# Up projection of a hybrid decoder layer as seven products of quadrants for each pair of blocks

### What is the reference?

```python
    for l in range(DEPTH):
        ...
        x = x + mix @ w_o[l]
        h2 = rms_norm(x, ln2_g[l])
        x = x + jnp.square(jax.nn.relu(h2 @ w_up[l])) @ w_down[l]
    return x
```

### Which lines change?

Blocks 4 to 31 of the up projection become 14 pairs. In a pair the output is cut by block and by half of the tokens, the width into two halves, and the output's four quadrants are put together from seven products with 256 columns and half of the width each: `P` (two products, with factors `G4` and `G3`), `A` (two, with quadrants of `h2`), `D` (one, with the weights' difference and `G1`), `B` (two, with `G6` and `G7`). The factors `G` are differences and sums of quadrants of `h2`, built and split once. The weights of `A` and `B` are sums of two quadrants each: one is copied in device memory, and the other added by an accumulating DMA, as for the down projection. ScalarE copies the bank of `A` to SBUF, VectorE adds and subtracts the banks, and relu with square becomes one VectorE operation, `scalar_tensor_tensor` with max (or min, where the output is held negated) and mult. In the down projection the first group of jobs becomes `m2, m5, m3, m1`, the second `m4, m6, m7`; the copies and accumulations for its sums are issued later, among the pairs.

```diff
+PAIRS = (N_UP - STARTED) // 2
-JOBS = [(m, i) for i in range(STEPS) for m in ("m2", "m5", "m1")]
-JOBS += [(m, i) for i in range(STEPS) for m in (("m3", "m4", "m6", "m7") if i else ("m3", "m6", "m7", "m4"))]
+GROUP_A, GROUP_B = ("m2", "m5", "m3", "m1"), ("m4", "m6", "m7")
+JOBS = [(m, i) for i in range(STEPS) for m in (GROUP_A if i < STEPS - 1 else ("m2", "m5", "m1", "m3"))]
+JOBS += [(m, i) for i in range(STEPS) for m in (GROUP_B if i else ("m6", "m4", "m7"))]
...
-    add("up", N_UP, 1024)
+    add("up", STARTED, 1024)
+    add("P", 1, 1024)
+    for p in range(PAIRS):
+        add("A", p + 1, 1024, first=p)
+        if p + 1 < PAIRS:
+            add("P", p + 2, 1024, first=p + 1)
+        add("B", p + 1, 1024, first=p)
...
+for _k in range(2 * PAIRS + len(SUM_JOBS)):
+    _at = _k // 2 if _k < 16 else _k - 8
+    COPIES.setdefault(PIECE_AT["cmp", 0] + _at, []).append(("up", _k) if _k < 2 * PAIRS else ("down", _k - 2 * PAIRS))
...
+            def add_up(b):
+                pool.wait_ge(*up_copied[b].at(BATCH * b + BATCH - 1))
+                for k in range(BATCH * b, BATCH * b + BATCH):
+                    pool.dma_start(up_sums[k], a["w_pairs"][k // 2, 1 + k % 2], accum_op=ALU.add,
+                                   max_dma_last_dim=4096).then_inc(*up_added[b].mark(k))
...
             def add_sum(k):
+                pool.wait_ge(*dense_done.at(("A", 3 + k // 3)))
...
+            for b in range(4, len(up_added)):
+                pool.wait_ge(*dense_done.at(("up", 0) if b == 4 else ("A", b - 5)))
+                add_up(b)
...
+            for p in range(PAIRS):
+                if p + 2 < PAIRS:
+                    split_hi(PIECE_AT["P", p + 2])
+                if p == PAIRS - 1:
+                    job_hi(0)
+                keep(p)
+                if p + 2 < PAIRS:
+                    diff_hi(p + 2)
+                if p + 1 < PAIRS:
+                    split_hi(PIECE_AT["B", p + 1])
+                if p + 2 < PAIRS:
+                    split_hi(PIECE_AT["A", p + 2])
...
+            diff_lo(0)
             ln_lows(0, "ln2")
+            factor_sum("G3", 1)
+            for g in ("G4", "G1", "G7"):
+                factor_sum(g, 0)
+            factor_low("G3", 1)
+            factor_low("G4", 0)
+            factor_sum("G3", 0)
+            factor_low("G1", 0)
+            factor_low("G7", 0)
+            factor_low("G3", 0)
+            factor_sum("G6", 0)
...
+            def squared(key, tile, op):
+                dve.wait_ge(*pair_out.at(key))
+                dve.scalar_tensor_tensor(tile, tile, 0.0, tile, op, ALU.mult).then_inc(*pair_squared.mark(key))
...
+            for p in range(PAIRS):
+                if p:
+                    diagonal_out(p - 1)
+                if p + 2 < PAIRS:
+                    split_lo(PIECE_AT["P", p + 2])
+                if p:
+                    squared(("diagonal", p - 1), diagonal(p - 1), ALU.min)
+                if p == 0:
+                    factor_low("G6", 1)
+                    factor_low("G6", 0)
+                if p == PAIRS - 1:
+                    job_lo(0)
+                cross_out(p)
+                if p + 2 < PAIRS:
+                    diff_of(p + 2)
+                first_out(p)
+                squared(("cross", p), cross(p), ALU.max)
+                if p + 2 < PAIRS:
+                    diff_lo(p + 2)
+                if p + 1 < PAIRS:
+                    split_lo(PIECE_AT["B", p + 1])
+                if p + 2 < PAIRS:
+                    split_lo(PIECE_AT["A", p + 2])
+                if p == 1:
+                    row_diffs(0)
+                if p and p % 2 == 0:
+                    row_diffs(p // 2)
...
-            for f in range(STARTED, N_UP):
-                pe.wait_ge(*relu_done.at(f - 4))
-                up(f, slice(0, SEQ)).then_inc(*dense_done.mark(("up", f)))
+            def pair_product(dst, w, g, start=True, onto=False):
+                g_h, g_l = rows_factor(g)
+                h, l = w
+                for k in range(KD // 2):
+                    pe.matmul(dst, h[:, k * P:(k + 1) * P], g_h[:, k, :], start=start and k == 0, stop=False, skip_group_check=onto)
+                    pe.matmul(dst, h[:, k * P:(k + 1) * P], g_l[:, k, :], start=False, stop=False, skip_group_check=onto)
+                    ins = pe.matmul(dst, l[:, k * P:(k + 1) * P], g_h[:, k, :], start=False, stop=k == KD // 2 - 1, skip_group_check=onto)
+                return ins
...
+            own_products(0)
+            for p in range(PAIRS):
+                sum_products(p)
+                if p + 1 < PAIRS:
+                    own_products(p + 1)
+                else:
+                    job(0)
+                last_products(p)
+            for d in range(1, len(JOBS)):
+                job(d)
```

More of the change, by code:

```diff
@@ L91, in weight_pieces @@
     add("wo", 8, 1024, first=3)
-    add("up", N_UP, 1024)
+    add("up", STARTED, 1024)
[5 more added lines that the diff above has]
+        add("B", p + 1, 1024, first=p)
     for i in range(STEPS):
         out.extend(("quad", (q, i), 1024, False) for q in (0, 3))
-    out.extend(("sum", job, 1024, False) for job in JOBS[3 * STEPS:])
+        out.append(("sum", ("m3", i), 1024, False))
+    out.extend(("sum", job, 1024, False) for job in JOBS[4 * STEPS:])
     return out
@@ L198 @@
 DENSE += [("wo", *job) for job in WO_JOBS]
-DENSE += [("up", f) for f in range(N_UP)]
+DENSE += [("up", f) for f in range(STARTED)]
 def last_user(piece):
@@ L425, in halves_of, with quads, s_halves, difference @@
             return w_hi[:, m, :], w_lo[:, m, :]
+        def quads(tile, width=4):
+            return tile.rearrange("p (c n) -> p c n", c=width)
         def job_halves(d):
-            if d >= RING + MORE:
-                return job_halves(d - RING - MORE)
+            d = d % SLOTS
             if d < RING:
-                return halves_of(PIECE_AT["up", FIRST_UP + d])
-            cols = slice(2 * (d - RING), 2 * (d - RING) + 2)
-            return [h[:, cols, :].rearrange("p k s -> p (k s)") for h in (act_hi, act_lo)]
+                return [quads(h) for h in halves_of(SPLITS[d - RING])]
+            k, cols = ((0, 0), (4, 2 * P), (0, 2 * P))[d - RING]
+            return [h[:, k:k + 4, cols:cols + 2 * P] for h in (act_hi, act_lo)]
+        def s_halves(d):
+            return s_all[:, d % S_RING, 0, :, :], s_all[:, d % S_RING, 1, :, :]
         def quadrant(of, i):
-            rows, k = of
+            k, rows = of
             return a_all[:, 4 * i + 2 * k:4 * i + 2 * k + 2, 2 * P * rows:2 * P * rows + 2 * P]
+        def difference(m, i):
+            return s_tmp[(3 * i + DIFF_OF[m]) % S_TMP]
         def factor(d):
             m, i = JOBS[d]
-            one, other = FACTOR[m]
-            return s_tmp[:, DIFFS.index((m, i)) % S_TMP, :, :] if other else quadrant(one, i)
+            return difference(m, i) if m in DIFF_OF else quadrant(QUARTER[m], i)
+        def rows_factor(g):
+            if g in G_AT:
+                return g_all[:, G_AT.index(g), 0, :, :], g_all[:, G_AT.index(g), 1, :, :]
+            k, cols = {"B11": (0, 0), "B22": (4, 2 * P), "G6": (0, 2 * P)}[g]
+            return act_hi[:, k:k + 4, cols:cols + 2 * P], act_lo[:, k:k + 4, cols:cols + 2 * P]
+        def g_part(g, a):
+            return g_tmp[{"G1": 0, "G4": 1, "G7": 2, "G3": 3, "G6": 5 - a}[g]]
+        def kept_rows(t, half):
+            if t == NT - 1:
+                return bias[:, 0:4, half * P:(half + 1) * P]
+            return n_q[:, :, (2 + half) * P:(3 + half) * P]
+        def pair_slots(p):
+            return a_all[:, STARTED + 2 * p:STARTED + 2 * p + 2, :].rearrange("p f (h s) -> p (f h) s", h=2)
+        def cross(p):
+            return pair_slots(p)[:, 1:3, :]
+        def diagonal(p):
+            return pair_slots(p)[:, 0::3, :]
+        def pair_sum(p):
+            return s_tmp[2 + p % 2]
         def const(name, parts=P):
@@ L623, in _ @@
                     sp.wait_ge(*sum_added[k % 2].at(k))
-                source = a["weights"][n, :, 0:width] if n < N_WEIGHTS else a["w_down"][i[0], i[1]] if what == "quad" else sums_dram[k]
-                sp.dma_start(raw[:, n % RAW, 0:width], source).then_inc(*raw_in[n % RAW].mark(n))
[L626 to L629, removed]
+                    source = sums_dram[k]
+                elif what in ("A", "B"):
+                    k = 2 * i + int(what == "B")
+                    sp.wait_ge(*up_added[k // BATCH].at(BATCH * (k // BATCH) + BATCH - 1))
+                    source = up_sums[k]
+                else:
+                    source = a["w_pairs"][i, 0] if what == "P" else a["w_down"][i[0], i[1]] if what == "quad" else a["weights"][n, :, 0:width]
+                sp.dma_start(raw[:, n % RAW, 0:width], source).then_inc(*raw_in[n % RAW].mark(n))
+                for kind, k in COPIES.get(n, ()):
+                    if kind == "up":
+                        sp.dma_start(up_sums[k], a["w_pairs"][k // 2, 0]).then_inc(*up_copied[k // BATCH].mark(k))
```

(187 more changed lines are left out.)

145 lines of the change are left out of this document (100 added, 45 removed).

### What did one profiled run look like?

How to read it: one execution, slowest core, us unless ns; L and a number is a source line. 1 busy time by engine, 2 the same in 40 slices (tenths; PEclk the granted TensorE clock), 3 DMA queues, 4 the chain that set the end, 5 groups by cost and what they waited for, 6 DMA issues and landing times.

```text
span 662.1 us, 10368 instructions
## 1 busy us (share of the span) xinstructions
PE 648.5 (98%) x3685; PEld 551.4 (83%) x3685; DVE 444.7 (67%) x827; ACT 338.2 (51%) x696; POOL 113.3 (17%) x169
## 2 busy tenths in 40 slices
PE   8999999999999999999999999999999999799998
PEld 5999888887789888888998888888888888588886
DVE  5666656589887879888524333333378999988855
ACT  6554675567896647574422222222245556665530
POOL 2426655222320101010111112111000000000000
PEclk9999999999999999999999999999999999899999
DMA  8341307260409215220499999999412444676623
GB/s 288 122 163 36 128 32 231 95 254 1 128 14 361 73 64 192 100 93 1 147 249 310 324 256 223 219 219 234 138 63 72 133 133 147 188 222 200 195 80 127
DMA packets 26469, 103.60 MB, mean 156 GB/s; under 512 B 3464, under 2 KB 3848, under 8 KB 25906
## 3 DMA queue, kind: packets, MB, share of 16 engines
q1 hardware_dynamic: 20610, 82.68, 36.0%
q0 software_dynamic: 5664, 20.20, 15.3%
q10 hardware_dynamic: 144, 0.07, 0.0%
HBM read 100.78 MB, written 35.70 MB: 206 GB/s over the span
## 4 chain that ended last, share of the span: by engine, by line
PE 80%; DVE 12%; issue 3%; ACT 3%; DMA 2%; SPq 0%; DVEq 0%; ACTq 0%
PE bank L1715 11%; PE bank L1717 11%; PE bank L1716 11%; PE bank L2064 9%; PE bank L2062 9%; PE bank L2063 9%; PE bank L1735 7%; PE bank L1967 3%; DVE s_lo L1629 2%; PE bank L1910 2%; PE bank L1949 2%; DVE w_lo L1633 2%; DVE act_lo L1633 2%; PE bank L1921 1%; PE bank L1922 1%
## 5 line engine op out<-in xcount | busy, mean ns | idle before, releaser
L2062 PE MATMUL bank<-act_hi,w_hi 128*128 128x512 f32 (+3 forms) x280 | 103.9, 371 | 0.0
L2064 PE MATMUL bank<-act_hi,w_lo 128*128 128x512 f32 (+3 forms) x280 | 103.6, 370 | 0.0
L2063 PE MATMUL bank<-act_lo,w_hi 128*128 128x512 f32 (+3 forms) x280 | 103.6, 370 | 0.0
L1715 PE MATMUL bank<-w_hi,act_hi 128*128 128x512 f32 (+3 forms) x224 | 89.2, 398 | 1.5 <-DVE w_lo L1154 0.6
L1656 DVE TENSOR_TENSOR a_all<-a_all 128x512 f32<-128x512 f32 x32 | 22.2, 692 | 93.6 <-ACT a_all L1134 93.6
L1717 PE MATMUL bank<-w_hi,act_lo 128*128 128x512 f32 (+3 forms) x224 | 79.7, 356 | 0.0
L1716 PE MATMUL bank<-w_lo,act_hi 128*128 128x512 f32 (+3 forms) x224 | 79.7, 356 | 0.0
L1134 ACT ACTIVATE a_all<-bank 128x512 f32<-128x512 f32 x32 | 19.1, 598 | 116.1 <-PE bank L2064 116.1
L1154 DVE TENSOR_TENSOR w_lo<-raw,w_hi 128x1024 fp32r<-128x1024 f32 (+3 forms) x56 | 63.6, 1143 | 11.0 <-ACT w_hi L820 11.0
L956 ACT ACTIVATE p_buf<-s_buf,stats 128x128 f32<-128x128 f32 (+3 forms) x96 | 53.7, 560 | 32.9 <-PE bank L1735 18.1
L2063 PEld LDWEIGHTS bank<-act_lo,w_hi 128*128 128x128 f32 x280 | 52.7, 188 | 8.8
(11 more groups left out here) (260 smaller groups left out, 1404.6 us busy)
## 6 DMA issues: line engine op xcount, KB each, us to landing
raw<-weights SPq DMA_DIRECT2D x54, 512.0 KB, 5.5
down_sums<-w_down SPq DMA_DIRECT2D x32, 512.0 KB, 6.3
down_sums<-w_down POOLq DMA_DIRECT2D x32, 512.0 KB, 8.2
raw<-down_sums SPq DMA_DIRECT2D x32, 512.0 KB, 3.5
raw<-w_down SPq DMA_DIRECT2D x16, 512.0 KB, 3.4
x<-x SPq DMA_DIRECT2D x8, 512.0 KB, 6.8
raw<-weights SPq DMA_DIRECT2D x7, 384.0 KB, 4.3
bias<-bias_by_distance POOLq DMA_DIRECT2D x1, 2048.0 KB, 9.1
```

The costliest lines, as they stand in the source:

```text
L1715: pe.matmul(dst, a_h, w_h, start=start, stop=False, skip_group_check=onto)
L2062: pe.matmul(dst, h[:, ws], act_hi[:, k, cols], start=k == 0, stop=False)
L2063: pe.matmul(dst, h[:, ws], act_lo[:, k, cols], start=False, stop=False)
L2064: ins = pe.matmul(dst, l[:, ws], act_hi[:, k, cols], start=False, stop=k == KD - 1)
```

### What were the times without the change?

| what | before |
|---|---|
| median of 3 runs | 663.47 us |
| profiled execution: own time, span | 663.92 us, 662.1 us |
| mean granted clock of TensorE | 0.997 |
| busy in the span: TensorE, VectorE, ScalarE, GpSimd | 648.5, 444.7, 338.2, 113.3 us |
| up projection's blocks from the fifth on | about 349 to 500 us |
| jobs of the down projection | about 501 to 659 us |
| VectorE operation on 128x512 fp32, 128x1024 fp32: duration | 0.685 us, 1.22 us |
| the same back to back, from start to start | 0.60 us, 1.14 us |
| ScalarE copy of 128x512, 128x1024 | 0.63 us, 1.05 us |
| DMA traffic in the span | 103.6 MB, mean 156 GB/s |

### What was expected?

The prediction took TensorE as the engine that sets the end: 663.5 - 11 (products) - 5 (down projection) + 7 (idle at two starts, late transfers) = 654 us, 8 times in 10 between 646 and 672 us.

### Faster or slower?

The edit cost 5.5% of the run time.

The changed kernel takes 700.91 us (median of 4 runs, 698.74 to 701.18) against 663.54 us before on the same chip: 1.0553 times, 95% interval 1.0529 to 1.0578. It is 37 us slower, where 654 us were forecast.

What follows compares the result with a forecast made beforehand.

Steps and rivals of the forecast that it cites:

- Products, 11 us less: Up projection's later blocks: 672 matmuls of 512 columns, 151 us, become 1,176 of 256 columns, 140 us; 11 us off TensorE.
- Late transfers, 3 us: Charge of 3 us on the whole kernel for transfers that land late.
- the unlikely case: Transfers around the pairs want about 229 us beside 140 us of products, so the kernel gets slower; slower had chance 0.22.
- The way to slower, 672 us: Around the pairs, loads and copies get only 60% of DMA engines; TensorE waits some 20 us, end near 672 us.
- The down projection, 5 us back and 2 us lost at its start: Four-job steps of the first group regain about 5 us of TensorE's lost time; 2 us idle charged where the stage begins.
- VectorE, 8.4 us a pair against 10.0: In the pairs, combining work on VectorE takes about 8.4 us a pair against TensorE's 10.0.
- 2 us of idle at the start of the pairs: Charge of 2 us of TensorE idle at the start; roughly 20 small operations build the factors before the first pair.
- the DMA term: The 3 us charged for late transfers within the 7 us of added costs.

### Why was the prediction wrong?

**The main cause of the 37 us is DMA load among the pairs.** The change put most of 32 copies and of 44 accumulating transfers of 512 KB beside the 42 loads that feed the products. From 340 to 480 us of the changed kernel plain transfers took 1.31 us of all 16 DMA engines each (52.1% of 140 us for 29.11 MB) and accumulating ones 2.67 us (50.0% for 13.76 MB): 74 x 1.31 + 44 x 2.67 = 214 us of transfers, beside 141 us of products. The DMA share was about 1.0 or more in every stretch of 10 us from 350 to 550 us, the loads of summed weights landed 12.7 us after issue (4.6 us where nothing but loads ran), TensorE idled 28.4 us, and its clock was half for about 24 us of the pairs, which by estimate costs at most 12 us more. With the down projection's copies and accumulations left out, 700.91 us fell to 662.76; with four copies of rows of `h2` out as well, which the change had given to ScalarE in the attention stage, to 660.96; with the last 12 accumulations for the up projection out too, to 651.37.

Step by step:

- *Products, 11 us less.* Right. The forecast was 1,176 matmuls of 256 columns at 0.119 us, 140 us against 151. Without transfers for sums among them the pairs took 141.2 us, against 152.4 us for the blocks before.
- *Late transfers, 3 us.* **This is the step that failed.** In this order of removal, leaving the transfers out gave 38.2 us (the down projection's) and 9.6 us (the 12 for the up projection), 48 us where 3 were charged. About 4 of the 38.2 may be a spell of half clock ahead of the pairs that the profiles of the other kernels don't show: in the profiled executions the pairs themselves fell from 184.3 to 149.1 us, and then to 141.2. The forecast had the total, 229 us of DMA time beside 140 us of products, and still treated it as the unlikely case.
- *The way to slower, 672 us.* The right mechanism, mis-sized: it let the loads and copies have 60% of the engines while the copies last and charged the rest of the accumulations nothing. In the trace they had 52% and the accumulations 50%; by estimate, the 75 us of loads and copies that the forecast spread over 125 us take 144 us at 52%, which makes its 20 us of waiting 39. The accumulations are released by the pairs' progress, three per pair, 8 us of DMA time, next to three loads and up to three copies, 8 us more, in a pair of 10 us. So when the pairs slow down, the accumulations are held back with them, and the loads gain nothing; this is argued from the code, and no run released them otherwise. With the 32 accumulations for the down projection left out and all copies kept the kernel took 668.33 us.
- *The down projection, 5 us back and 2 us lost at its start.* Right in the first part, mis-sized in the second: from 161.4 us to 160.4. The four-job steps run without gaps, as forecast. But at the third job TensorE waits 2.5 us for VectorE, which must first finish the last pair (its split of that job's weights ends at 546.60 us, TensorE starts at 546.70), and for about 3.4 us after that the clock is half: matmuls start 0.43 us apart, not 0.225. By estimate that is some 4 us where 2 were charged, and so about 5 us did come back in the steps.
- *VectorE, 8.4 us a pair against 10.0.* Right: 17.09 of 20 us busy, about 8.5 us in a pair of 9.94, with no wait of TensorE in the pairs where the transfers for sums were left out.
- *2 us of idle at the start of the pairs.* Not there: no such wait in the run with nothing but loads. Instead the four copies of rows on ScalarE cost 2.0 us of TensorE's waits in the attention stage, which the forecast had not seen.

Without the DMA term the forecast's terms give 663.5 - 11 - 5 + 4 = 651.5 us, and the kernel with only loads among the pairs took 651.37. That agreement is partly chance: this kernel is also without ScalarE's four copies (1.8 us), the 2 us charged at the start of the pairs didn't come, and the start of the down projection cost about 2 us more than charged.

Two other explanations were ruled out. Freeing the raw buffer of a pair's first piece earlier left the time at 698.71 us, with 30.2 us of waits. And the copies' place ahead of the loads in one queue is harmless by itself: with them and without the down projection's accumulations, TensorE ran gaplessly from 410 us to the end of the pairs, and copies went between its loads until about 455 us. A ring of more than three raw buffers, which would let SyncE issue loads earlier, was not tried. The accumulations run from another queue, GpSimd's, and took the engines' time all the same. The Trainium skill, "DMA: Bandwidth & Descriptors", section "Issuing engines are not separate DMA queues", says that DMAs from every issuing engine run on the same 16 DMA engines and interleave; by that rule, the trace agrees: 52.1% and 50.0% for the two queues, a full share between them.

### What carries over to other kernels?

A product saved by combining weights in device memory is paid in DMA time: count each transfer at its measured cost (here an accumulation at about twice a plain transfer), add them over the stage, and where the sum exceeds the stage, forecast a longer stage instead of leaving it to the tail. The excess, here 214 - 141 = 73 us, was an upper bound: the pairs grew by 43 us over what they take with nothing but loads, as some of the transfers ran before and after them. A wait that names VectorE may be a load two steps behind it; the chain of waits and the DMA share of the stretch tell. Transfers that don't depend on the stage belong where the engines are idle: with the copies and 8 accumulations issued before the pairs, 28 of the 37 us came back.

### What did the runs show of the hardware?

- Counted from 340 to 480 us, an accumulating transfer of 512 KB within device memory took 2.84 us of all 16 DMA engines before and 2.67 us in the changed kernel, a plain one 1.41 and 1.31 us, and 1.56 us where nothing but loads ran (43.4% of 140 us for 20.45 MB). Plain loads with copies between them moved 312 GB/s at a share of 0.84 without delaying TensorE; with accumulations among them the engines were full at 252 to 320 GB/s in the stretches shown.
- After waits of TensorE near 295 us (2.5 us in three pieces, the longest 1.2 us), the clock was granted at half (1.2 of 2.4 GHz) from about 298 to 308 us in the profile of the changed kernel. It stayed full after the same waits in the profile of the kernel without the down projection's copies and accumulations, where the pairs began 4.0 us earlier. What short waits cost varied between executions by this much:

```profile
300.00:310.00 10.00, 10.00 (x47) 8.84 (x46) 5.73 (x20) 2.34 (x8) 0.00 (x0) 0.60 0.01 2
```

```profile
300.00:320.00 20.00, 18.95 (x134) 17.29 (x134) 15.70 (x43) 8.50 (x23) 1.50 (x3) 1.00 0.00 1
```
